# All low halves of the weights and of the normalised input on VectorE, in an fp32 encoder layer on 8 cores

## What was changed

Every low half is made by DVE, in the order of the calls below; POOL keeps the constants, `dist` and the decay masks. PE waits for one semaphore each for early pieces, input parts and late pieces. Removed from POOL are `lo(1)`, parts 0 and 1 of both blocks, its 49 early low halves and its 22 late ones.

```diff
-POOL_PARTS = ((0, 1), (0, 1))
...
-DVE_LO = {"c": (0, 2, 3), "k": (1,), "q": (0, 1, 4, 6), "zg": (0, 3, 4, 7), "attn": (1, 3, 5, 7)}
-LO_BY = ["dve" if _p[-1] in DVE_LO.get(_p[0], ()) else "pool" for _p in PIECES]
-LO_BY[PIECES.index(("zg", 3, KT - 1))] = "pool"
...
         @block.gpsimd
...
-            lo(1)
-            h_low(0)
-            for n in range(LEAD, PIECE["c", G - 1] + LEAD + 1):
-                lo(n)
-            h_low(1)
-            for n in range(PIECE["k", 0], PIECE["tile", 0]):
-                lo(n + LEAD)
...
-                n0 = PIECE["tile", i]
-                lo(n0 + LEAD)
                 if i == STEPS - 1:
                     decay_args(PAIRS - 1)
-                for n in range(n0 + 1, beside(i).stop if i + 1 < STEPS else NP1):
-                    lo(n + LEAD)
...
-            for m in range(1, NP2, 2):
-                pool.wait_ge(S("l_hi_done"), m + 1)
-                gp.tensor_tensor(llo[m % RAW2][:], lraw[m % RAW2][:], lhi[m % RING2][:].bitcast(F32), ALU.subtract
-                                 ).then_inc(S("l_lo_done1"), 1)
...
         @block.vector
...
+            def h_block(b):
+
+                for part in range(XQ):
+                    h_part(b, part)
+                    if part:
+                        h_low(b, part - 1)
+                h_low(b, XQ - 1)
...
             lo(0)
+            lo(1)
             dve.wait_ge(S("cols_landed"), 16)
-            h_tiles(0)
-            h_low(0)
+            h_block(0)
             lo(2)
             lo(3)
             c_sum(0)
+            lo(LEAD)
             sum_squares(1, 0)
...
             sum_squares(1, 3)
-            for n in range(LEAD, PIECE["c", 1] + LEAD + 1):
-                lo(n)
+            lo(PIECE["c", 1] + LEAD)
             mean_x(1)
             spread_x(1)
...
-            h_tiles(1)
-            h_low(1)
+            h_block(1)
             conv_c()
...
             for n in range(PIECE["c", 2], PIECE["tile", 0]):
                 lo(n + LEAD)
             dt_chain()
...
             def late_lo(m):
-                if m < NP2 and m % 2 == 0:
+                if m < NP2:
...
             late_lo(0)
+            late_lo(1)
...
             y_pair(PAIRS - 1)
-            for m in (4, 6):
+            for m in range(3, 6):
                 late_lo(m)
             for t in range(12, 16):
                 y_low(t)
+            for m in range(6, 8):
+                late_lo(m)
             rms(0, 3, 4, INNER, "y")
-            late_lo(8)
+            for m in range(8, XT // 2 + LEAD2):
+                late_lo(m)
...
-            late_lo(10)
-            for m in range(KT // 2):
+            for m in range(KT // 2 - 1):
                 late_lo(LPIECE["out", m] + LEAD2)
...
+            late_lo(LPIECE["out", KT // 2 - 1] + LEAD2)
             rms(9, 10, 11, D, "x1")
```

More of the change, by code:

```diff
@@ L417, in _ @@
                          allow_small_or_imprecise_dtypes=True))
[L419 to L431, removed]
             pool.wait_ge(S("dist_negated"), 1)
@@ L877, in spread_x, with h_part @@
                                  r.unsqueeze(2).to_broadcast(shape), ALU.mult).then_inc(S("diag_done"), 1)
-            def h_tiles(b):
-                dve.wait_ge(S("rms_spread"), b + 1)
-                for k in range(KT):
+            def h_part(b, part):
+                if part == 0:
+                    dve.wait_ge(S("rms_spread"), b + 1)
+                for k in (QK * part, QK * part + 1):
                     xk = xr[b][:, k, :] if b == 0 else halves(xr[b][:, k, :])
@@ L884, in h_tiles, with h_low @@
                                             ).then_inc(S("hx_done"), 1)
[L886 to L892, removed]
+            def h_low(b, part):
+                u = b * XQ + part
+                dve.wait_ge(S("h_hi_done"), u + 1)
+                _, ks, c = x_part(u)
+                ve.tensor_tensor(h_lo[:, ks, c], xr[b][:, ks, :], h_hi[:, ks, c].bitcast(F32), ALU.subtract
+                                 ).then_inc(S("h_lo_done"), 1)
+            def h_block(b):
[4 more added lines that the diff above has]
+                h_low(b, XQ - 1)
             def lo(n):
-                if n < NP1 and LO_BY[n] == "dve":
+                if n < NP1:
                     dve.wait_ge(S("w_hi_done"), n + 1)
                     ve.tensor_tensor(wlo[n % RAW1][:], wraw[n % RAW1][:], whi[n % RING1][:].bitcast(F32), ALU.subtract
-                                     ).then_inc(S("w_lo_dve"), 1)
+                                     ).then_inc(S("w_lo_done"), 1)
             def conv(i):
@@ L1181, in late_lo @@
             def late_lo(m):
-                if m < NP2 and m % 2 == 0:
+                if m < NP2:
                     dve.wait_ge(S("l_hi_done"), m + 1)
                     ve.tensor_tensor(llo[m % RAW2][:], lraw[m % RAW2][:], lhi[m % RING2][:].bitcast(F32), ALU.subtract
-                                     ).then_inc(S("l_lo_done0"), 1)
+                                     ).then_inc(S("l_lo_done"), 1)
             def y_low(t):
@@ L1317, in ready @@
             def ready(n):
-                sem, value = lo_done(n)
-                pe.wait_ge(S(sem), value)
+                pe.wait_ge(S("w_lo_done"), n + 1)
             def block_cols(b):
@@ L1366, in h_ready @@
             def h_ready(b, part):
-                sem, value = h_lo_done(b, part)
-                pe.wait_ge(S(sem), value)
+                pe.wait_ge(S("h_lo_done"), b * XQ + part + 1)
             def dt_block(b):
@@ L1629, in late @@
                 m = LPIECE[name]
-                pe.wait_ge(S(f"l_lo_done{m % 2}"), m // 2 + 1)
+                pe.wait_ge(S("l_lo_done"), m + 1)
                 w = 2048 // per
```

## What the kernel has to compute

```python
h = rmsnorm(x, pre_mix_norm)
proj = h @ w_in
z, xBC, dtf_raw, dtb_raw, q, k, v, gate_a, gate_b = split(proj)
xBC = silu(depthwise_conv(xBC, conv_w, conv_b))      # 5 taps
xs, Bm, Cm = split(xBC)
dt_f, dt_b = softplus(dtf_raw + bias_f), softplus(dtb_raw + bias_b)
y = bidirectional_ssd(xs, dt_f, dt_b, A_f, A_b, Bm, Cm) + D_skip * xs
y_ssd = rmsnorm(y * silu(z), ssd_norm) @ w_ssd_proj
y_attn = windowed_gqa(q, k, v, sink) @ w_attn_proj   # 16 heads, 4 kv heads, window 128
mix = (sigmoid(gate_a) * y_ssd + sigmoid(gate_b) * y_attn) @ w_out
x = x + rmsnorm(mix, post_mix_norm)
g, u = split(rmsnorm(x, pre_ffn_norm) @ w_ffn_in)
x = x + rmsnorm((silu(g) * u) @ w_ffn_out, post_ffn_norm)
```

## Baseline

| | |
|---|---|
| Runs of the kernel before | 699.32 and 702.42 us, median 700.87 |
| The profiled execution | 706.18 us |
| Its span (first to last instruction, slowest core, 6) | 704.6 us |
| Spans of the eight cores | 689.3 to 704.6 us |
| Granted clock of TensorE, mean, cores 0 to 5 / 6 and 7 | 0.947 to 0.958 / 0.888 and 0.882 |

### One profiled run, no edit

How to read it: one execution, slowest core, us unless ns; L and a number is a source line. 1 busy time by engine, 2 the same in 40 slices (tenths; PEclk the granted TensorE clock), 3 DMA queues, 4 the chain that set the end, 5 groups by cost and what they waited for, 6 DMA issues and landing times.

```text
span 704.6 us, 8585 instructions; the slowest of 8 cores (689.3 to 704.6 us)
## 1 busy us (share of the span) xinstructions
PE 633.5 (90%) x2786; PEld 512.7 (73%) x2786; DVE 511.4 (73%) x548; ACT 344.9 (49%) x400; POOL 351.8 (50%) x145
## 2 busy tenths in 40 slices
PE   6898995999999998999988889889698779999985
PEld 2697774887787887788866677768586556888863
DVE  4889498664766676565758768887787675489995
ACT  4644452542734454334533445354567446767741
POOL 2445182342331532212636734584588164789992
PEclk9878786888899999899999999997688688889999
DMA  8931070312121012030435354344699876899930
GB/s 242 294 120 57 30 240 2 62 59 30 34 49 38 31 40 52 30 60 31 149 55 156 120 93 144 123 119 105 194 280 342 293 238 220 282 329 338 341 142 30
DMA packets 22155, 98.56 MB, mean 140 GB/s; under 512 B 2464, under 2 KB 2784, under 8 KB 16352
## 3 DMA queue, kind: packets, MB, share of 16 engines
q1 hardware_dynamic: 19728, 93.79, 42.1%
q10 hardware_dynamic: 2384, 4.23, 4.6%
HBM read 97.45 MB, written 0.56 MB: 139 GB/s over the span
## 4 chain that ended last, share of the span: by engine, by line
PE 52%; DVE 15%; POOL 12%; issue 10%; ACT 4%; DMA 2%; POOLq 2%; SPq 1%; DVEq 0%; ACTq 0%
PE ps L1301 9%; PE ps L1302 9%; PE ps L1303 9%; DVE cacc L916 5%; POOL llo L510 4%; PE ps L1309 4%; PE ps L1310 4%; PE ps L1312 4%; POOL wlo L430 3%; PE ps L1423 3%; DMA wraw<-wp 2%; DVE dt_q L974 2%; ACT whi L523 2%; DVE praw L911 2%; PE ps L1409 2%
## 5 line engine op out<-in xcount | busy, mean ns | idle before, releaser
L430 POOL TENSOR_TENSOR wlo<-wraw,whi 128x1024 fp32r<-128x1024 f32 x49 | 129.2, 2653 | 238.9 <-ACT whi L523 231.5
L1301 PE MATMUL ps<-h_all,whi 128*128 128x512 f32 (+1 forms) x336 | 141.8, 422 | 4.9 <-POOL wlo L430 4.9
L510 POOL TENSOR_TENSOR llo<-lraw,lhi 128x2048 fp32r<-128x2048 f32 x22 | 123.1, 5615 | 40.9 <-ACT lhi L760 40.9
L1302 PE MATMUL ps<-h_all,whi 128*128 128x512 f32 (+1 forms) x336 | 137.7, 410 | 0.0
L1303 PE MATMUL ps<-h_all,wlo 128*128 128x512 f32 (+1 forms) x336 | 137.5, 409 | 0.0
L916 DVE SCALAR_TENSOR_TENSOR cacc<-praw,cols_sb,cacc 128x1024 f32<-128x1024 f32 x80 | 130.3, 1629 | 8.9 <-DVE cacc L916 0.5
L1184 DVE TENSOR_TENSOR llo<-lraw,lhi 128x2048 fp32r<-128x2048 f32 x23 | 98.1, 4279 | 17.9 <-ACT lhi L760 17.7
L760 ACT CAST lhi<-lraw 128x2048 fp32r<-128x2048 f32 x45 | 85.4, 1910 | 28.1 <-PE ps L1312 21.2
L523 ACT CAST whi<-wraw 128x1024 fp32r<-128x1024 f32 x76 | 77.7, 1047 | 29.6 <-DMA wraw<-wp 29.0
L554 ACT COPY praw<-ps 128x512 f32<-128x512 f32 x40 | 23.5, 587 | 133.3 <-PE ps L1303 133.3
L1301 PEld LDWEIGHTS ps<-h_all,whi 128*128 128x128 f32 x336 | 68.8, 205 | 24.2 <-issue 11.4
(11 more groups left out here) (234 smaller groups left out, 1122.2 us busy)
## 6 DMA issues: line engine op xcount, KB each, us to landing
lraw<-wp SPq DMA_DIRECT2D x45, 1024.0 KB, 9.3
wraw<-wp SPq DMA_DIRECT2D x76, 512.0 KB, 6.3
seg<-cum_d ACTq DMA_DIRECT2D x16, 256.0 KB, 7.0
xr<-xt SPq DMA_DIRECT2D x4, 640.0 KB, 14.7
xr<-xt SPq DMA_DIRECT2D x4, 384.0 KB, 6.3
post<-post SPq DMA_DIRECT2D x2, 512.0 KB, 6.4
x_res<-x_own SPq DMA_DIRECT2D x1, 512.0 KB, 6.4
out<-result SPq DMA_DIRECT2D x2, 256.0 KB, 2.0
```

The costliest lines, as they stand in the source:

```text
L430: gp.tensor_tensor(wlo[n % RAW1][:], wraw[n % RAW1][:], whi[n % RING1][:].bitcast(F32), ALU.subtract).then_inc(S("w_lo_pool"), 1)
L510: gp.tensor_tensor(llo[m % RAW2][:], lraw[m % RAW2][:], lhi[m % RING2][:].bitcast(F32), ALU.subtract).then_inc(S("l_lo_done1"), 1)
L1301: te.matmul(dst, wh[:, w], cols_(h_hi, k), start=k == 0, stop=False, skip_group_check=True)
L1302: te.matmul(dst, wh[:, w], cols_(h_lo, k), start=False, stop=False, skip_group_check=True)
```

## Timing with the edit

Run time went down by 5.2%.

The changed kernel is faster: the ratio of its time to that of the kernel before is 0.948, with a 95% interval of 0.942 to 0.953. It took 664.9 to 668.8 us, against the 699.3 and 702.4 shown for the kernel before. These times and all ratios leave out executions in which a pair of cores or more ran at a lower granted clock for part of the time (with them the median of the changed kernel is 677.8), and "none" stands for a ratio where too few others are left. As a second measure I give the **core median**, the median span of the cores at their kernel's usual clock, good to about 1 us: 692.7 before, 660.5 after, 32 us less.

The account below looks back on a forecast made before the run. TensorE, busy 90% of the span, was taken as the bound, losing time in waits. Terms summed to -12.1 us on core 6, with -20 taken for core 0; between them -17 gave 684 us, range 669 to 702.

Parts of the forecast that it names:

- The v pieces: Start of the kernel: v low halves queued behind VectorE's block and conv_c, so TensorE waits 20.1 us at the v rows.
- The dt chain: Seven VectorE instructions ahead of the sums fall from 17.62 to 5.7 us, with some 5 us waited at q7; -3.6 us.
- the stage up to the sums: From the start of the v rows to the end of dt_sums: -7.8 us, made of -6.1 + 1.9 - 3.6.
- Steps 1 to 12: Tile loop: one extra 1.2 us low half a step, a wait with slower clock in step 8; +2.5 us.
- Steps 13 to 19 and the last turn: End of the tile loop: waits for seg, silu and low halves mostly go, -20.7 us; last turn's conv wait halves, -2.8.
- the 11 that I had named as a sign of being wrong: Steps 13 to 19: the prediction is wrong if conv starts later than 11 us after the turn.
- The rival on the slower side: Steps 13 to 19: late casts make low halves hold up conv; +4 us, 705 us; chance 0.18.
- The FFN: FFN: TensorE bounds it once VectorE makes all low halves; -3.4 us on core 6, from 3.1 of waits.
- Attention's end, ssd, out: After the tile loop: -3.2 us of waits, +2.5 for a slower clock while TensorE waits 8 us for merged; -0.7.
- The reference: Whole kernel: terms summed on core 6 to -12.1 us, -20 taken for core 0, -17 between the two.
- the third case: Start of the kernel: no wait at the v rows, 16 us less, 668 us, or a still larger gain; chance 0.12.

Follow-up runs that it names:

- v_early: The changed kernel with the two v pieces' low halves made ahead of the second normalisation block on VectorE; ratio to the kernel before 0.926, core median 644.2 us.
- loop_shared: The changed kernel with GpSimd given back its earlier low halves in steps 13 to 19 and the attention pieces; core median 686.9 us, no ratio.
- late_shared: The changed kernel with every odd late low half (ssd, out, FFN) given back to GpSimd; ratio to the kernel before 0.980, core median 678.6 us.
- late_split: As late_shared, but each of GpSimd's late low halves cut into eight instructions of 256 columns; ratio to the kernel before 0.993, core median 690.6 us.
- idle_work: The changed kernel with GpSimd given FFN work nothing waits for, multiplications up to block 4, then subtractions; core median 665.6 us, no ratio.

## Looking back

### Why the prediction was right, and where it was wrong

*The direction and the mechanism* were right: VectorE alone is quicker than both engines together, and it has less to do than before with 75 instructions more.

*The v pieces.* 20.1 us forecast, 19.5 found, and the v rows at 67.1 where 66.9 was worked out. v_early shows it was order alone. The slow clock behind the wait was there too: the 24 matmuls of L1442 started within 10.2 us, those of L1481 before within 8.5, which is 1.7 more against the 1.9 forecast.

*The dt chain* came down from 17.62 us to 5.46 (5.7 forecast). The wait that takes its place, at q7, was put at 5 and is 7.6. Even so the stage up to the sums gave 3.6 us more than forecast.

*Steps 1 to 12* were put at +2.5 and are at -0.7. I charged a wait and a slower clock that did not come in this size.

*Steps 13 to 19 and the last turn:* -23.5 forecast, -21.4 found, and 23.9 came back on core 5 in loop_shared. `seg` is as forecast. `conv` was the narrow place: on core 0 it starts 9.6 to 13.0 us after the turn, in two of six steps clearly beyond the 11 that I had named as a sign of being wrong, and the waits for `silu` in steps 13 to 18 are 3.9 us on cores 0 and 3 and not below 2 (2.0 or less on the six others). The last turn kept 5.1, where half of 6.2 was forecast. The rival on the slower side had its mechanism in the kernel, at a fraction of its price.

*The FFN* was the plainest fault. I took it at 3.4 by adding the recorded waits of TensorE, though the rows gave the rate: a pair in 6.58 us. TensorE's pair takes 5.44, and 5.7 where the transposes of `f_tok` stand among its matmuls, so nine pairs lose 9 x 0.9 to 9 x 1.1, 8 to 10. Found: 9.4, and 9.4 in late_shared. A wait list gives the idle time only, and part of the loss is in the busy column. The price that I worked out from the GPSIMD Engine Reference (the Trainium skill, section 3.1), 0 for this term, was wrong for a like reason: each engine's own duration agrees with the runs (2.29 us on VectorE, 4.6 on GpSimd where it wasn't held up), but they come one after the other, not side by side.

*Attention's end, ssd, out.* -0.7 forecast, -8.4 found on core 0 (-2.8 on core 5, where the kernel before had the shorter stand-still). I priced the 7.2 us behind `y_pair` as a slow `y_pair`, of which 3.2 would go. It was short adds and a low half standing still behind long instructions of GpSimd, as late_shared shows them, and TensorE's waits for low halves there went from 10.7 us on core 0 (2.8 and 7.9) to 4.7. `merged` waits 6.1, against 8 forecast.

*The reference.* I summed on core 6, whose clock was 0.888, and took -20 for core 0 without a sum of its own. Core 0 gained 31.3 us. Against the -12.1 that was summed this is 19.2 more: 13.7 are the FFN and ssd terms, 7.6 the stages up to step 12, and steps 13 to 19 gave 2.1 less.

The time fell where the third case was put (668), though not for its reason: the wait at the v rows was there in full. A larger gain elsewhere paid for it.

### What to carry to other kernels

Where two engines split a stream of instructions with two SBUF inputs each, compare the pair's time, as recorded back to back, with the consumer's pair and with one engine alone; here that product of rate and count priced the change, and the sum of waits didn't. When all of them go to one engine, what is left to gain lies in the order: two calls of 1.2 us at the wrong side of a block cost 16 us, and the idle place was in the trace. A short instruction whose duration is now 0.4 and now 4 us is the sign to look for on the other engine's timeline.

### What was not expected of the hardware

- VectorE's stand-still can outlast many short GpSimd instructions: 17.54 us for one of 2.28, and 11.02 for one of 0.43, behind a back-to-back series of 256-column parts (late_split; each core had at least one such). Cutting GpSimd's work short need not free VectorE.
- A low half that was held up ended 2.1 to 2.2 us after GpSimd's last instruction in late_shared, late_split and idle_work, an add 0.2 to 0.3 us after it: nearly their whole own time.
- A one-input GpSimd instruction of 2.8 us and more delayed VectorE's low halves by at most 0.85; two-input ones of 1.9 to 2.7 by up to 1.69 (idle_work).
- Cut into eight, GpSimd's low half of 2048 columns took 7.0 us in place of 6.1 beside VectorE.
